# Modulation sums in four column groups: the accumulator as the moving side of TensorE

### What is the reference?

```python
c_act = jax.nn.silu(c)                                   # 1 x 1024
ada = (c_act @ w_ada[l] + b_ada[l]).reshape(c.shape[0], 3, 3, D_MODEL)
mod = lambda i, j: ada[:, i, j][:, None, :]
h = x * (1.0 + mod(0, 1)) + mod(0, 0)
x = layer_norm(ALPHA * x + 0.5 * mod(0, 2) * swiglu(h, ffn1_w_in[l], ffn1_w_out[l]), ...)
h = x * (1.0 + mod(1, 1)) + mod(1, 0)
y = token_mixer(h, ...)
x = layer_norm(ALPHA * x + mod(1, 2) * y, ...)
h = x * (1.0 + mod(2, 1)) + mod(2, 0)
x = layer_norm(ALPHA * x + 0.5 * mod(2, 2) * swiglu(h, ffn2_w_in[l], ffn2_w_out[l]), ...)
```

### What was edited?

TensorE now holds a narrow block of zeros with one column of ones as weights (32 columns of `one_col`), and `acc` is the moving side: four matmuls for each chunk, one in each group of 32 columns, 256 values each. The position of the column of ones sends each chunk to a row of its own in its group, so three chunks (and later four) gather in one half of bank 6. VectorE copies the gathered rows to SBUF, TensorE turns them with two transposes into the other half of the bank, and VectorE adds the bias for all the chunks of the group. One wait is added for VectorE, before it writes an `acc` buffer again, and the waits on `ada_taken` count the new steps. GpSimd fills `one_col` with three memsets at the start.

```diff
-TURN_IN = {6: 0, 10: 1, 14: 2, 18: 3}
-TURN_OUT = {0: 4, 3: 5, 6: 6}
+SUM_IN = {6: 0, 10: 1, 14: 2, 18: 3}
+SUM_OUT = {0: 4, 3: 5, 6: 6}
+ADA_GROUPS = (range(0, 3), range(3, N_ADA))
+COPY_FIRST, TURN_FIRST, ADD_FIRST = 15, 16, 17
+
+def group_of(n):
+    return int(n >= ADA_GROUPS[1].start)
+
+def sums_count(n):
+    return n + 1 + group_of(n)
...
+        ada_rows = [at("ada_rows0", [P, 2 * P], O_SCR + 4096), at("ada_rows1", [P, 2 * P], O_ADARAW + 16384)]
...
+            gp.memset(one_col[:, 0:3], 0.0)
+            gp.memset(one_col[:, 4:], 0.0)
+            gp.memset(one_col[:, 3:4], 1.0)
...
-            def turn_modulation(n):
-
-                pe.wait_ge(ada_used, PER_CHUNK * (n + 1))
-                need(pe, ada_taken, n)
-                for m in range(KT):
-                    ins = pe.matmul(psum[:, 6, 2 * m:2 * m + 2], acc[:, n % ADA_SLOTS, m * P:(m + 1) * P],
-                                    ones[:, 0:2], start=True, stop=True)
-                ins.then_inc(ada_cols, 1)
+            def sum_modulation(n):
+
+                group = ADA_GROUPS[group_of(n)]
+                pe.wait_ge(ada_used, PER_CHUNK * (n + 1))
+                if n == ADA_GROUPS[1].start:
+                    pe.wait_ge(ada_taken, 2)
+                first = 3 - (n - group.start)
+                for q in range(4):
+                    ins = pe.matmul(psum[32 * q:32 * q + 32, 6, 0:2 * P], one_col[:, first:first + 32],
+                                    acc[:, n % ADA_SLOTS, 2 * P * q:2 * P * q + 2 * P],
+                                    start=(n == group.start), stop=(n == group.stop - 1))
+                ins.then_inc(ada_cols, 1)
+
+            def turn_modulation(i):
+
+                pe.wait_ge(ada_taken, 2 * i + 1)
+                for h in range(2):
+                    ins = pe.transpose(psum[:, 6, 2 * P + P * h:3 * P + P * h], ada_rows[i][:, P * h:P * h + P], ident[:, :])
+                ins.then_inc(ada_cols, 1)
...
                     need(pe, hidden_made, taken)
-                    if c in TURN_IN:
-                        turn_modulation(TURN_IN[c])
+                    if c in SUM_IN:
+                        sum_modulation(SUM_IN[c])
+                    if c == TURN_FIRST:
+                        turn_modulation(0)
...
-                    if m in TURN_OUT:
-                        turn_modulation(TURN_OUT[m])
+                    if m in SUM_OUT:
+                        sum_modulation(SUM_OUT[m])
...
-                pe.wait_ge(ada_taken, N_ADA)
+                turn_modulation(1)
...
-            def modulation(n):
-
-                first = 8 * ADA_CHUNKS[n]
-                dve.wait_ge(ada_cols, n + 1)
-                dve.tensor_tensor(ada[:, first:first + 8], psum[:, 6, 0:2 * KT:2],
-                                  colv[:, C_BADA + first:C_BADA + first + 8], ALU.add).then_inc(ada_taken, 1)
+            def copy_sums(i):
+
+                dve.wait_ge(ada_cols, sums_count(ADA_GROUPS[i][-1]))
+                dve.tensor_copy(ada_rows[i][:, :], psum[:, 6, 0:2 * P]).then_inc(ada_taken, 1)
+
+            def add_bias(i):
+
+                first, n = ADA_CHUNKS[ADA_GROUPS[i].start], len(ADA_GROUPS[i])
+
+                def by_chunk(cols):
+                    return cols.rearrange("p (n q h) -> p h n q", q=4, h=2)
+
+                dve.wait_ge(ada_cols, sums_count(ADA_GROUPS[i][-1]) + 1)
+                for h in range(2):
+                    turned_ = psum[:, 6, 2 * P + P * h:3 * P + P * h].rearrange("p (q c) -> p c q", c=32)[:, 0:n, :]
+                    ins = dve.tensor_tensor(by_chunk(ada[:, 8 * first:8 * (first + n)])[:, h], turned_,
+                                            by_chunk(colv[:, C_BADA + 8 * first:C_BADA + 8 * (first + n)])[:, h], ALU.add)
+                ins.then_inc(ada_taken, 1)
...
+                    if step == 0 and n >= ADA_SLOTS:
+                        dve.wait_ge(ada_cols, sums_count(n - ADA_SLOTS))
...
-                    if c in TURN_IN:
-                        modulation(TURN_IN[c])
+                    if c == COPY_FIRST:
+                        copy_sums(0)
+                    if c == ADD_FIRST:
+                        add_bias(0)
...
-                    if m in TURN_OUT:
-                        modulation(TURN_OUT[m])
+                    if m == LATE - 1:
+                        copy_sums(1)
...
                 squares(LATE - 1)
+                add_bias(1)
```

More of the change, by code:

```diff
@@ L330, in build @@
         cst = at("cst", [P, 2, N_PAIRS], o + 256)
-        assert o + 288 <= 229376
+        one_col = at("one_col", [P, 36], o + 288)
+        assert o + 288 + 144 <= 229376
         Pc = at("Pc", [P, N_PAIRS, CPAD], E + 15744)
@@ L1560, in residual @@
                     if m == 0:
-                        dve.wait_ge(ada_taken, 1)
+                        dve.wait_ge(ada_taken, 2)
                         link(dve.tensor_scalar(mod[:, 4, :], ada[:, 8 * 2:8 * 3], 0.25, None, ALU.mult))
                     if m == 3:
-                        dve.wait_ge(ada_taken, 3)
+                        dve.wait_ge(ada_taken, 2)
                         dve.wait_ge(x_scaled, 8)
@@ L1679, in _ @@
             dve.wait_ge(h_hi_done, 3 * KT)
-            dve.wait_ge(ada_taken, N_ADA)
+            dve.wait_ge(ada_taken, 4)
             dve.tensor_scalar(own_gates[:, 0, :], ada[:, 8 * 5:8 * 6], 0.5, None, ALU.mult)
```

### What did one profiled run look like?

One profiled execution on the slowest core, in us unless ns is written; L12 is line 12 of the kernel. 1 busy time (PEld: TensorE's weight loads), 2 busy tenths in 40 slices (PEclk: granted clock), 3 DMA queues, 4 the chain that ended last, 5 costly groups with the idle time before them and its releaser, 6 DMA issues.

```text
span 603.7 us, 7876 instructions; the slowest of 8 cores (597.1 to 603.7 us)
## 1 busy us (share of the span) xinstructions
PE 579.7 (96%) x3150; PEld 433.0 (72%) x3150; DVE 285.6 (47%) x487; ACT 178.7 (30%) x266; POOL 203.5 (34%) x101
## 2 busy tenths in 40 slices
PE   7999999999999999999999999999999999999863
PEld 4677887888888888888888888899797554533310
DVE  3643798665565565566355452049531622410002
ACT  3444743323323323324222123126322432200010
POOL 0333455444354354353445454436334000000000
PEclk8999998999999999999999999999999999999997
DMA  8992758566465456466566778228999999999991
GB/s 218 351 339 86 240 187 249 180 202 206 154 201 203 149 208 201 148 200 199 195 203 189 218 232 268 67 71 249 321 330 328 334 341 325 334 337 321 336 333 38
DMA packets 49908, 140.21 MB, mean 232 GB/s; under 512 B 5328, under 2 KB 10320, under 8 KB 48464
## 3 DMA queue, kind: packets, MB, share of 16 engines
q1 hardware_dynamic: 49728, 139.63, 71.2%
q10 hardware_dynamic: 144, 0.08, 0.1%
HBM read 139.42 MB, written 0.26 MB: 231 GB/s over the span
## 4 chain that ended last, share of the span: by engine, by line
PE 82%; DMA 9%; DVE 4%; issue 1%; SPq 1%; POOL 1%; ACT 1%; DVEq 0%; ACTq 0%
PE psum L629 19%; PE psum L631 19%; PE psum L630 19%; PE psum L728 13%; DMA ring<-in_ffn_out 3%; DMA ada_raw<-in_ada_w 3%; DMA ada_first<-in_ada 3%; PE psum L644 2%; DVE acc L1524 1%; PE psum L938 1%; PE psum L756 1%; PE psum L889 1%; PE psum L870 1%; PE psum L657 1%; POOL w_lo L595 1%
## 5 line engine op out<-in xcount | busy, mean ns | idle before, releaser
L595 POOL TENSOR_TENSOR w_lo<-raw,w_hi 128x1024 fp32r<-128x1024 f32 x74 | 185.4, 2507 | 240.7 <-ACT w_hi L1088 240.6
L629 PE MATMUL psum<-h_hi,w_hi 128*128 128x512 f32 x352 | 139.0, 395 | 0.0
L630 PE MATMUL psum<-h_lo,w_hi 128*128 128x512 f32 x352 | 137.9, 392 | 0.0
L631 PE MATMUL psum<-h_hi,w_lo 128*128 128x512 f32 x352 | 137.7, 391 | 0.0
L1524 DVE SCALAR_TENSOR_TENSOR acc<-ada_raw,cact,acc 128x512 f32<-128x512 f32 x98 | 115.5, 1215 | 40.4 <-DMA ada_raw<-in_ada_w 40.2
L1088 ACT ACTIVATE w_hi<-raw 128x1024 fp32r<-128x1024 f32 x74 | 78.0, 1054 | 63.4 <-PE psum L631 49.4
L629 PEld LDWEIGHTS psum<-h_hi,w_hi 128*128 128x128 f32 x352 | 66.5, 189 | 16.0 <-issue 2.5
L631 PEld LDWEIGHTS psum<-h_hi,w_lo 128*128 128x128 f32 x352 | 66.5, 189 | 14.2
L630 PEld LDWEIGHTS psum<-h_lo,w_hi 128*128 128x128 f32 x352 | 66.4, 189 | 13.5
L629 PE MATMUL psum<-act_hi,w_hi 128*128 128x512 f32 (+1 forms) x198 | 72.9, 368 | 0.0
L631 PE MATMUL psum<-act_hi,w_lo 128*128 128x512 f32 (+1 forms) x198 | 72.4, 366 | 0.0
(11 more groups left out here) (289 smaller groups left out, 710.0 us busy)
## 6 DMA issues: line engine op xcount, KB each, us to landing
ada_raw<-in_ada_w SPq DMA_DIRECT2D x112, 256.0 KB, 4.3
raw<-in_ffn_in SPq DMA_DIRECT2D x44, 512.0 KB, 3.9
ring<-in_ffn_in SPq DMA_DIRECT2D x32, 512.0 KB, 10.0
ring<-in_mix_w SPq DMA_DIRECT2D x24, 512.0 KB, 10.8
ring<-in_ffn_out SPq DMA_DIRECT2D x22, 512.0 KB, 16.9
ada_first<-in_ada SPq DMA_DIRECT2D x8, 1024.0 KB, 15.1
raw<-in_ffn_out SPq DMA_DIRECT2D x16, 448.0 KB, 3.6
ring<-in_ffn_in SPq DMA_DIRECT2D x16, 384.0 KB, 16.5
```

Of the source, the lines that this page charges most:

```text
L595: gp.tensor_tensor(w_lo[:, p % 4, :], raw[:, p % 2, :], w_hi[:, p % 4, :].bitcast(F32), ALU.subtract).then_inc(split_done, 1)
L629: pe.matmul(o_, w_hi[:, wslot, ws], xh, start=first, stop=False)
L630: pe.matmul(o_, w_hi[:, wslot, ws], xl, start=False, stop=False)
L631: return pe.matmul(o_, w_lo[:, wslot, ws], xh, start=False, stop=last)
```

### What were the times without the change?

| | before |
|---|---|
| median of 3 runs | 607.87 us (607.84 to 608.99) |
| the profiled execution | 605.54 us |
| its span, slowest core (7) | 603.7 us |
| spans of the 8 cores | 597.1 to 603.7 us |
| mean granted clock of core 7 | 0.988 |
| TensorE busy | 579.7 us, 96% |
| VectorE busy | 285.6 us, 47% |
| GpSimd busy | 203.5 us, 34% |
| ScalarE busy | 178.7 us, 30% |
| chain that ended last | PE 82%, DMA 9%, DVE 4% |
| DMA engines busy, last 12 of 40 slices of the span | 9 tenths or more in 11 of them |

### Faster or slower?

Change in run time: -1.3%.

| | before | after |
|---|---|---|
| median | 607.87 us (3 runs, 607.84 to 608.99) | 601.16 us (4 runs, 600.77 to 601.32) |
| ratio to before, 95% interval | | 0.9872 (0.9852 to 0.9891) |
| the profiled execution | 605.54 us | 600.77 us |
| its span | 603.7 us | 598.9 us |
| spans of the 8 cores | 597.1 to 603.7 us | 594.9 to 598.9 us |

The medians are 6.7 us apart and the interval of the ratio allows 6.6 to 9.0 us.

A forecast was written before the change was run, and what follows sets the result against it. The prediction took TensorE in the first feed-forward stage as the bound: 12.6 us removed, 5.3 us of sums and 0.8 us of transposes added, net 6.5 us, plus a possible 0.3 us from the clock; 601.1 us, range 599.3 to 603.3 us.

The forecast's parts named there:

- TensorE bounds the first feed-forward: First feed-forward stage: TensorE hardly rests, its chain covers 82% of the span; time spared comes off the end until another engine takes over.
- The old turns cost 7 x 1.80 = 12.6 us: Seven removed turns between products: first 1.92 us, later ones 1.68 us, product behind each 0.35 us where 0.23 us is normal.
- A sum costs 0.55 us and 0.20 us behind it: Seven added sums of four overlapping matmuls in the first feed-forward stage: 7 x 0.75 = 5.3 us, sized from row L657.
- The two pairs of transposes: Two added turns of two transposes on TensorE: 0.22 us each time and 0.20 us behind, together 0.8 us.
- Net 6.5 us: TensorE's whole saving in the first feed-forward stage: 12.6 - 5.3 - 0.8 = 6.5 us.
- VectorE's copies are off the path: VectorE's copies and bias additions cost nothing: it is busy 47% of the span, each a chunk of products from its reader.
- The stage fed by the ring of weights: Last third of the span, DMA engines 90% busy or more: moves forward whole, since the first stage frees the ring's slots.
- A bonus of 0.3 us from the clock: First turn, after a wait for VectorE, took 0.24 us longer, as if at a lower clock; a shorter turn may save 0.3 us.
- The strongest way to the other side: Sums' matmuls do not overlap: eight of 379 ns make 3.0 us, not 1.68 us; kernel near 618 us; slower given 0.03.

### Why the time fell by 6.7 us, and what of the prediction held

The main cause is TensorE's own time between its panels of products. Before, each of seven turns loaded eight 128x128 blocks of `acc` as weights to move two columns through them, 1.68 us, and 0.12 us more at the product behind. After, the accumulator is the moving side of four matmuls with 32 weight columns, and the four column groups work at the same time: 0.57 us, and 0.20 us at the product behind. With the four matmuls sent to one column group, all else unchanged, a sum took 1.84 us and the kernel 606.4 us, where the changed kernel took 597.6 us on the same chip (and the kernel before 605.0 us): 8.8 us measured, 7 x 1.27 = 8.9 us by the trace. On that chip nothing is hidden and nothing is added on the way to the end.

Point by point:

- **TensorE bounds the first feed-forward, and what it is spared reaches the end.** Right, by the pair of numbers above, on that chip; for what the last third of the span gave back elsewhere, see below.
- **The old turns cost 7 x 1.80 = 12.6 us.** Right; 45.37 us from turn to turn before and 44.32 us from sum to sum after give a difference of 1.05 us, with 1.80 - 0.77 = 1.03 us by the parts.
- **A sum costs 0.55 us and 0.20 us behind it.** Measured 0.57 and 0.20 us, 5.4 us for seven where 5.3 us were forecast. A row of the same shape elsewhere in the kernel, eight such matmuls in 1.00 us, carried this estimate.
- **The two pairs of transposes that the change adds cost 0.8 us together, 0.22 us each and 0.20 us behind each.** Too high: an interval between sums with a pair in it is 0.25 us longer than one without (44.57 against 44.32 us), 0.5 us for both. The 0.22 us are right; the product behind took 0.23 us, its normal time, so the 0.20 us behind did not come. The trace has them behind the 32 weight columns of a sum, and not behind the 128 of a transpose.
- **Net 6.5 us, with 0.3 us from the clock 6.8 us, and 601.1 us in all.** By the trace 6.85 us; measured 6.7 us between the medians, 7.4 us on the chip of the one-group experiment, and 11.6 us on a third one with a lower clock. That the forecast met the median of 601.16 us within 0.1 us is partly luck: the executions of the kernel before lay between 605.5 and 609.0 us, and what some of them gave back behind the last sum, below, is half as large as the gain.
- **VectorE's copies are off the path.** Right: in the profiles of the changed kernel TensorE doesn't wait before either pair of transposes on any core. A kernel with seven copies and seven sets of bias additions in place of two each took 639.25 us beside 639.16 us for the changed one, though a difference of 1 or 2 us would be lost in the spread there.
- **The stage fed by the ring of weights moves forward as a whole.** Right on one chip, and not in the first pair of profiles. There core 7 ended its last turn 226.4 us before the end (603.7 - 375.61 - 1.68), and behind the change its last sum 230.3 us before it (598.7 - 367.84 - 0.57), so 3.9 us were given back; on the eight cores it was 2.9 to 5.8 us, and their median stretch went from 224.95 to 228.65 us. That is one reason why the spans of these two profiles are only 4.8 us apart. These are the busy times of core 7 in that stage, the kernel before and then the changed one, in stretches that begin 7 us apart (window us, its length, busy us of PE, PEld, DVE, ACT and POOL with instructions, granted clock, the share of time in which the DMA engines were busy, GB/s):

```profile
480.00:520.00 40.00, 39.43 (x238) 19.23 (x235) 9.88 (x30) 11.13 (x22) 0.00 (x0) 1.00 1.01 332
520.00:560.00 40.00, 39.80 (x202) 15.62 (x203) 8.12 (x23) 5.51 (x12) 0.00 (x0) 1.00 1.00 333
```

```profile
473.00:513.00 40.00, 39.40 (x241) 19.74 (x240) 8.53 (x26) 12.05 (x24) 0.00 (x0) 1.00 1.00 323
513.00:553.00 40.00, 39.84 (x198) 14.81 (x197) 7.80 (x21) 4.57 (x9) 0.00 (x0) 1.00 1.00 327
```

  The DMA engines are busy all the time in both, at 332 and 333 GB/s before and 323 and 327 GB/s after. On the chip where the kernel before took 605.0 us and the changed one 597.6 us, the same stretch was 225.5 us before (600.1 - 372.94 - 1.68, core 0) and 227.2 us after (594.5 - 366.76 - 0.57), 226.8 and 223.4 us on core 7, and its median over the cores 225.85 and 225.25 us, so nothing was given back; the rates there, as medians of the cores, were 328 and 328 GB/s before and 328.5 and 330 GB/s after. So of the two pairs it is the one with the slower transfers that lost time there. Why the rate fell in the first pair was not tried, and whether the change has a part in it stays open.
- **A bonus of 0.3 us from the clock, read from a first turn that took 0.24 us longer after a wait for VectorE, "as if at a lower clock".** The sign was misread, but a fall of the clock at that place does exist, larger than forecast and only on some cores. During that turn the clock stood at 1.00, as the first row of busy times below shows; on another chip a first turn behind a wait took the same 1.92 us on a core whose clock stayed at 1.00 behind it too. What differs in the trace is the first weight load: it starts 0.03 us ahead of the first matmul behind the wait (98.83 and 98.86 us) and 0.22 us ahead where there is no wait (145.67 and 145.89 us). The fall of the clock comes behind the turn. In the profile of before, TensorE's matmuls on cores 2 and 7, the two slowest, waited 1.7 and 0.8 us for VectorE ahead of the first turn. This is the chain of waits of core 7 behind that turn, and the busy times of the same stretch (the granted clock is the third number from the end):

```profile
100.78 0.41 PE psum L629
101.18 0.43 PE psum L630
...
104.17 0.36 PE psum L631
104.53 0.23 PE psum L629
```

```profile
98.10:100.80 2.70, 1.94 (x17) 1.97 (x18) 2.70 (x4) 1.06 (x1) 1.61 (x2) 1.00 0.89 207
100.80:104.20 3.40, 3.40 (x9) 2.66 (x9) 2.94 (x5) 1.28 (x2) 0.81 (x1) 0.51 0.85 263
```

  The clock stood at 0.51 for 3.4 us, about the 1.2 GHz level. From first to last turn these two cores took 276.75 us, the undisturbed ones 274.92 us: 1.83 us lost. Behind the change core 3 waited for VectorE in the same place, 1.3 us (between the products and the sum at 101.95 us), and its products went on at 0.23 us:

```profile
98.92 2.90 DVE acc L1567
101.82 0.14 issue
101.95 0.64 PE psum L663 x8
102.59 0.43 PE psum L645
103.02 0.23 PE psum L646
```

  From first to last sum it took 268.96 us, the other cores 268.89 to 268.94 us. So on cores that wait the change may also save a fall of the clock. That it was the short sum and not chance isn't shown: in the kernel before on the chip of the 605.0 us, core 5 waited 0.7 us and its clock fell (0.57 from 100.6 to 104 us, first to last turn 276.75 us), and core 1 waited 1.1 us and its clock held (275.12 us); of the changed kernel only one core waited that long. A turn made twice as long, without any wait, let the clock fall behind most of the turns (631.8 us against 605.0 us). The Trainium skill, "TensorE: Matmul & The Clock Gate", section "HAM oscillation — how this bites in real kernels", ties such falls to gaps in which the engine is idle. In the doubled turns it was never idle and the clock still fell to 0.50, so in this kernel a gap is not needed.
- **The strongest way to the other side: without overlap a sum takes 8 x 379 ns = 3.0 us, and the kernel 618 us.** It did not come, and it was mis-sized too: really without overlap a sum takes 1.84 us, 0.23 us for an instruction, and the kernel 606.4 us, about the 605.0 us of before on that chip. The 379 ns are the length of one instruction from start to end, and instructions that follow one another in one group start 0.23 us apart.

The form of the change is one that the Trainium skill names in "TensorEngine Tiling (Array Packing)", section "Performance Considerations": where one side has 32 columns or fewer, swap what is loaded and what is moved and use four column tiles. Under "Theoretical Speedup" the page gives up to four times for 32 columns or fewer; the runs here show 3.2 times, 1.84 against 0.57 us. The same page says under "Key Properties" that a change of the tiling mode drains TensorE, and the trace agrees with it: the first full-width product behind a sum takes 0.43 us in place of 0.23 us, and behind two full-width transposes 0.23 us. The drain itself is not visible, and behind the old full-width turn, too, the product took 0.35 us.

One thing stays open. On the chip where TensorE's mean clock was 0.87 to 0.91, the kernel before took 650.8 us, the changed one 639.2 us and the one with a single column group 646.4 us. TensorE's time between the panels would put the last beside the first; it is 4.4 us faster, and no trace of the kernel before was taken there.

### What carries over to other kernels?

When a sum over partitions needs only a column or two of ones, make the ones the weights, narrow, and let the data move, in as many column groups as the output can be spread over; measure the gain between the panels that it interrupts, since it counts one to one where TensorE is the bound and nothing behind it takes the time back. Size a new operation by a row of the same shape in the same kernel, as a chain and not as one instruction: 379 ns alone was 0.23 us in a queue and 0.07 us in four groups. Keep runs of matmuls with very few moving columns short, above all behind a wait, because their cost may be the clock of the products behind them.

### What did the runs show of the hardware that was not expected?

- A run of 32 float32 matmul instructions with two moving columns, 3.5 us and without a pause, let the granted clock fall from 1.00 to 0.50 for some 5 us (core 0, 100.6 to 105.8 us), and five of the six intervals between such runs were 1.6 to 3.2 us longer for it. 16 of them, 1.68 us, let it fall on three cores on which TensorE had waited 0.7 to 1.7 us ahead of them, and not on one that had waited 1.1 us, nor on the other cores of the two profiles of the kernel before.
- One chip granted TensorE 0.87 to 0.91 of the full clock, as a mean over a core's span, in all kernels. The change brought 11.6 us there (650.8 to 639.2 us), and 6.7 and 7.4 us in the two other pairs. These are the busy times of the changed kernel on that chip, core 0, by stretches: the clock goes between 0.81 and 0.99 or more every 8 to 16 us, with TensorE busy all the time in both, and a product takes 0.26 us in place of 0.23 us at the lower one.

```profile
153.00:161.80 8.80, 8.80 (x40) 6.66 (x39) 3.80 (x5) 1.58 (x2) 3.38 (x2) 0.82 0.58 177
161.80:170.30 8.50, 8.50 (x38) 6.98 (x37) 6.14 (x7) 2.82 (x4) 2.61 (x1) 0.99 0.58 179
170.30:186.00 15.70, 15.70 (x61) 13.09 (x60) 7.38 (x9) 3.44 (x5) 7.55 (x3) 0.81 0.53 171
```
